# Coefficients spread into dense matrices, and the up table multiplied in whole, in a decoder layer with product-key experts

## The edit

The up rows of the four prompt tiles are no longer gathered. When a prompt tile's 128 coefficients per token are known, its keys and coefficients are transposed; for each token VectorE makes two one-hot matrices over (choice, key), one of them times the coefficient, and TensorE multiplies them into that token's 128 x 128 coefficients. ScalarE copies these out, stage by stage, and stores them in DRAM. After the fourth tile's are stored, the product runs: in eight passes of 16 blocks the up table is read once, in plain transfers of 128 rows, and each block is multiplied with the coefficients of all four tiles (which are reloaded per pass), two matmuls of 512 columns a tile, into all eight PSUM banks. The sample tile still gathers its up rows and sums them all on VectorE. All five tiles are finished at the end. Buffers move: nine slots for down rows throughout, instead of five and then eight.

```diff
+DENSE = [0, 1, 2, 3]
+S_FIRST = FIRST[SAMPLE] * TOPK
+D_SLOTS, U_SLOTS = 9, 5
+BLOCKS, BLOCK = NKEY // TOPK, TOPK
+QUADS = P // 4
+def built_from(t):
+    return TOPK * (FIRST[t] + STEPS[t] - 1) + 1
+        if _t == DENSE[-1]:
+            _at = built_from(_t) + 2 + _q // 4
+        else:
+            _at = built_from(_t) + 3 + 7 * (_q // 4) + _q % 4
+PASSES = [(_b, DENSE) for _b in range(BLOCKS)]
+DENSE_ROWS = [(_p, _b, _k, _ts) for _p, (_b, _ts) in enumerate(PASSES) for _k in range(BLOCK)]
+X_SLOTS = 6
...
             for u in range(EVENTS):
                 if u + LEAD < EVENTS:
                     down_row(u + LEAD)
-                up_row(u)
+                if u >= S_FIRST:
+                    up_row(u)
...
+            def spread(t, q):
+                n = QUADS * t + q
+                pe.wait_ge(s_hot, n + 1)
+                if n >= 2:
+                    pe.wait_ge(s_cev, n - 1)
+                for k in range(4):
+                    mm = nc.tensor.matmul(bank[6 + n % 2][:, k * P:(k + 1) * P], hots[:, n % 2, 0, k, :],
+                                          hots[:, n % 2, 1, k, :], start=True, stop=True)
+                mm.then_inc(s_cfull, 1)
+            def dense():
+                evacuated(pe, fill_base(LASTG, "query") + 2 * NH)
+                for n, (p, b, k, ts) in enumerate(DENSE_ROWS):
+                    if k == 0:
+                        pe.wait_ge(s_piece[p % 2], 16 * PIECES_BEFORE[p])
+                    if n == 0:
+                        pe.wait_ge(s_cev, QUADS * len(DENSE))
+                    slot, use, _ = X_AT[n]
+                    pe.wait_ge(s_xrow[slot], 16 * use)
+                    for t in ts:
+                        coefs = piece(p, t).rearrange("p (n i) -> p i n", i=BLOCK)[:, k, :]
...
+                        for half in range(2):
+                            mm = nc.tensor.matmul(bank[2 * t + half][:, :], coefs, x_row(slot)[:, half * 512:(half + 1) * 512],
+                                                  start=not rows_before, stop=not rows_after)
+                    mm.then_inc(s_dense, 1)
+                    yield
...
             for e in range(-LEAD, EVENTS + 1):
-                if e >= 1 and by_pe(e - 1):
-                    sum_row(e - 1)
+                if e in TURN_AT:
+                    turn_choice(TURN_AT[e])
+                for t, q in BUILD.get(e, []):
+                    spread(t, q)
...
-            fold_sums()
+            for _ in product:
+                pass
...
+            def one_hots(t, q):
...
+                for k in range(4):
+                    high, low, weight = (turned_keys[:, a, 4 * q + k:4 * q + k + 1] for a in range(3))
+                    nc.vector.tensor_scalar(hots[:, n % 2, 0, k, :], iota_f[:], low, weight, ALU.is_equal, ALU.mult)
+                    ins = nc.vector.tensor_scalar(hots[:, n % 2, 1, k, :], iota_f[:], high, None, ALU.is_equal)
+                ins.then_inc(s_hot, 1)
...
+            for order, t in enumerate([SAMPLE] + DENSE):
+                finish(order, t)
```

More of the change, by code:

```diff
@@ L70 @@
                       "weigh": TOPK * 8 - LEAD + 15}
[L73 to L106, removed]
+DENSE = [0, 1, 2, 3]
+S_FIRST = FIRST[SAMPLE] * TOPK
+S_ROWS = EVENTS - S_FIRST
+D_SLOTS, U_SLOTS = 9, 5
+def places(slot_of_row, rows):
+    uses, last, out = {}, {}, {}
+    for u in rows:
         s = slot_of_row(u)
         uses[s] = uses.get(s, 0) + 1
-        out.append((s, uses[s], last.get(s)))
+        out[u] = (s, uses[s], last.get(s))
@@ L110, in places @@
         last[s] = u
     return out
[L114 to L125, removed]
@@ L130 @@
-AHEAD = 3
+D_AT = places(lambda u: u % D_SLOTS, range(EVENTS))
+U_AT = places(lambda u: (u - S_FIRST) % U_SLOTS, range(S_FIRST, EVENTS))
+STAGE_ROW, HOT_ROW = 9, 11
+BLOCKS, BLOCK = NKEY // TOPK, TOPK
+QUADS = P // 4
+def built_from(t):
+    return TOPK * (FIRST[t] + STEPS[t] - 1) + 1
+BUILD = {}
+for _t in DENSE:
+    for _q in range(QUADS):
+        if _t == DENSE[-1]:
+            _at = built_from(_t) + 2 + _q // 4
+        else:
+            _at = built_from(_t) + 3 + 7 * (_q // 4) + _q % 4
+        BUILD.setdefault(_at, []).append((_t, _q))
@@ new lines, with stage_of @@
+TURN_AT = {built_from(_t) + 1: _t for _t in DENSE}
+BEHIND = {_t: 0 if _t == DENSE[-1] else 2 for _t in DENSE}
+TURNED_AT, SET_DOWN = {}, {}
+for _at, _t in TURN_AT.items():
+    TURNED_AT[_at + BEHIND[_t]] = _t
+for _at, _quads in BUILD.items():
+    for _t, _q in _quads:
+        SET_DOWN.setdefault(_at + BEHIND[_t], []).append((_t, _q))
+STAGES = 3
+def stage_of(t, part):
+    return 1 + part % 2 if t == DENSE[-1] else 0
+STAGE_USES = {}
+_used = [0] * STAGES
+for _t in DENSE:
+    for _part in range(BLOCKS):
+        _s = stage_of(_t, _part)
+        STAGE_USES[_t, _part] = _used[_s]
+        _used[_s] += 1
@@ new lines @@
+STAGE_TOTAL = list(_used)
+STAGE_AFTER = {_t: [sum(stage_of(_u, _p) == _s for _u in DENSE[:DENSE.index(_t) + 1] for _p in range(BLOCKS))
+                    for _s in range(STAGES)] for _t in DENSE}
+PASSES = [(_b, DENSE) for _b in range(BLOCKS)]
+DENSE_ROWS = [(_p, _b, _k, _ts) for _p, (_b, _ts) in enumerate(PASSES) for _k in range(BLOCK)]
+X_SLOTS = 6
+X_AT = places(lambda n: n % X_SLOTS, range(len(DENSE_ROWS)))
+PIECES = [0, 0]
+PIECES_BEFORE = []
+for _p, (_, _ts) in enumerate(PASSES):
+    PIECES[_p % 2] += len(_ts)
+    PIECES_BEFORE.append(PIECES[_p % 2])
@@ L295, in table_number @@
     return sum(len(tables(j)) for j in range(g)) + tables(g).index((what, kind))
[L299 to L320, removed]
+FINAL_LOADS = ("gate", "gain", "residual 0", "residual 1", "residual 2", "residual 3", "sample gate", "sample residual")
+FINAL_AT = built_from(DENSE[-1]) + 12
 def build(nc, x_prompt, x_sample, cache_k, cache_v, page_table, c_prompt, c_sample, w_ada, b_ada,
@@ L504, in chunk_place, with final_row @@
                 return wbuf[:, s]
-            first = D_EARLY + 2 * (s - NW)
+            first = D_SLOTS - 2 + 2 * (s - NW)
             return ring[:, first:first + 2, :].rearrange("p s d -> p (s d)").rearrange("p (k n) -> p k n", k=KC)
         def d_row(s):
-            return ring[:, s, :] if s < D_EARLY else wrows[:, (s - D_EARLY) * D:(s - D_EARLY + 1) * D]
+            return ring[:, s, :]
         def u_row(s):
[L512 to L521, removed]
+            return (hTf[:, 0:D], hTf[:, D:2 * D], qTf[:, 0:D], qTf[:, D:2 * D], vv[:, 4, :])[s]
+        def final_row(what):
+            return {"gate": fin[:], "gain": tab[:, 0, :], "residual 0": tab[:, 1, :], "residual 1": h2keep[:, 2, :],
+                    "residual 2": h2keep[:, 0, :], "residual 3": WsT[:].rearrange("p g t -> p (g t)"),
+                    "sample gate": sgf[0:NS, :], "sample residual": h2keep[0:NS, 1, :]}[what]
         qh = U[:, 2048:3072].rearrange("p (b a n) -> p b a n", b=2, a=2)
@@ L589, in build @@
         s_ex = sem("s_ex")
-        s_gd = [sem(f"s_gd{i}") for i in range(D_LATE)]
-        s_gu = [sem(f"s_gu{i}") for i in range(U_LATE)]
-        s_up = s_gu + s_gd
+        s_gd = [sem(f"s_gd{i}") for i in range(D_SLOTS)]
+        s_up = [sem(f"s_up{i}") for i in range(U_SLOTS)]
         s_dotted = sem("s_dotted")
@@ L596, in build @@
         s_coef = sem("s_coef")
-        s_diag = sem("s_diag")
-        s_psum = sem("s_psum")
+        s_ct = sem("s_ct")
+        s_ctv = sem("s_ctv")
+        s_hot = sem("s_hot")
+        s_cfull = sem("s_cfull")
+        s_cev = sem("s_cev")
+        s_cst = [sem(f"s_cst{i}") for i in range(STAGES)]
+        s_piece = [sem("s_piece0"), sem("s_piece1")]
+        s_xrow = [sem(f"s_xrow{i}") for i in range(X_SLOTS)]
+        s_dense = sem("s_dense")
+        s_fold = sem("s_fold")
+        s_folded = sem("s_folded")
         s_dsum = sem("s_dsum")
         s_chosen = sem("s_chosen")
-        s_comb = sem("s_comb")
-        s_xps = sem("s_xps")
         s_fin = sem("s_fin")
-        s_finu = sem("s_finu")
         s_fv, s_fs, s_fy = sem("s_fv"), sem("s_fs"), sem("s_fy")
@@ L651, in consumed, with coefs_stored, places_consumed @@
                 eng.wait_ge(s_full[f % 2], f // 2 + 1)
+        def coefs_stored(eng, t):
+            for i in range(STAGES):
+                if STAGE_AFTER[t][i]:
+                    eng.wait_ge(s_cst[i], 16 * STAGE_AFTER[t][i])
+        def places_consumed(eng, first, count):
+            for s in range(first, first + count):
+                consumed(eng, max(n for n in range(len(CHUNKS)) if CHUNK_AT[n][0] == NW + s))
         def load_scores(eng, c):
@@ L793, in _, with load_pieces, load_row @@
                 load_through("query", g, NH - 1)
+            stored_scores(sp, LASTG, NH - 1)
+            for i in range(2):
+                scored(sp, LASTG, i, NH)
+            sp.wait_ge(s_kst, 16 * TILES)
+            sp.wait_ge(s_vst, 16 * TILES)
+            sp.wait_ge(s_x1st, 16 * TILES)
+            stored = []
+            def load_pieces(p, ts):
+                b = PASSES[p][0]
+                if p >= 2:
```

(148 more changed lines are left out.)

153 lines of the change are left out of this document (59 added, 94 removed).

## The computation

```python
experts = jnp.take_along_axis(cand_e, best_j, axis=-1)      # 128 * first key + second key
gates = jax.nn.softmax(best_s, axis=-1)
act = jax.nn.gelu(jnp.einsum('nd,nhkd->nhk', xb, expert_down[experts]), approximate=False)
coef = (gates * act.astype(jnp.float32)).astype(xb.dtype)
return jnp.einsum('nhk,nhkd->nd', coef, expert_up[experts])
```

## The kernel as it stood

| what | value |
|---|---|
| median of 3 runs | 2246.42 us (2245.92 to 2254.05) |
| profiled execution's span | 2259.2 us |
| TensorE (PE) busy | 1781.4 us, 79% |
| VectorE (DVE) busy | 1544.0 us, 68% |
| ScalarE (ACT) busy | 548.8 us, 24% |
| GpSimd (POOL) busy | 1294.4 us, 57% |
| bytes moved | 843.69 MB, mean 373 GB/s |
| chain that ended last | PE 29%, DMA 25%, DVE 16%, POOL 13% |

### Its profile

One profiled execution on the slowest core, in us unless ns is written; L12 is line 12 of the kernel. 1 busy time (PEld: TensorE's weight loads), 2 busy tenths in 40 slices (PEclk: granted clock), 3 DMA queues, 4 the chain that ended last, 5 costly groups with the idle time before them and its releaser, 6 DMA issues.

```text
span 2259.2 us, 24518 instructions
## 1 busy us (share of the span) xinstructions
PE 1781.4 (79%) x7694; PEld 1199.5 (53%) x7694; DVE 1544.0 (68%) x3454; ACT 548.8 (24%) x1192; POOL 1294.4 (57%) x1196
## 2 busy tenths in 40 slices
PE   4989779899995958977889768875787777776675
PEld 2779768777874636744677237653553222322121
DVE  1221486897878677789786567778667766778874
ACT  1240113873111211254210312111222212211210
POOL 0020175755556646678754646666667777766674
PEclk9999989999998979978975769997899999999898
DMA  9998799989999989999999799999999999999997
GB/s 344 418 323 329 268 340 415 412 334 329 397 390 358 392 340 398 412 398 328 400 400 339 297 391 399 412 401 346 413 408 372 402 408 409 408 401 369 359 389 290
DMA packets 216481, 843.69 MB, mean 373 GB/s; under 512 B 26527, under 2 KB 32855, under 8 KB 194848
## 3 DMA queue, kind: packets, MB, share of 16 engines
q0 software_dynamic: 167168, 605.66, 69.4%
q1 hardware_dynamic: 35044, 215.27, 24.3%
q10 hardware_dynamic: 14140, 21.19, 2.7%
HBM read 825.22 MB, written 16.80 MB: 373 GB/s over the span
## 4 chain that ended last, share of the span: by engine, by line
PE 29%; DMA 25%; DVE 16%; POOL 13%; issue 8%; DVEq 5%; ACT 2%; ACTq 1%; POOLq 0%
DMA gather_ring<-in_expert_down,expert_numbers 16%; PE bank L932 10%; PE bank L923 8%; DMA gather_ring<-in_expert_up,expert_numbers 7%; PE bank L1278 6%; POOL gather_ring L887 6%; POOL gather_ring L868 6%; DVE gather_ring L2041 4%; DVE expert_sums L2072 3%; PE bank L1144 2%; POOL weight_chunks L868 1%; POOL v_tokens L887 1%; ACTq L1341 1%; DVE score_scratch L1945 1%; PE bank L965 1%
## 5 line engine op out<-in xcount | busy, mean ns | idle before, releaser
L868 POOL DMA_INDIRECT gather_ring<-in_expert_down,expert_numbers x510 | 598.2, 1173 | 527.7 <-DVE expert_dots L2041 274.2
L1278 PE MATMUL bank<-gather_ring,coef_diagonals 128*128 128x512 f32 (+1 forms) x1128 | 621.2, 691 | 326.8 <-DMA gather_ring<-in_expert_up,expert_numbers 210.4
L887 POOL DMA_INDIRECT gather_ring<-in_expert_up,expert_numbers x531 | 567.8, 1069 | 238.3 <-issue 143.2
L2041 DVE CUSTOM_DVE_ANT_0 gather_ring<-gather_ring,h_tiles 128x1024 f32<-128x1024 f32 x410 | 500.1, 1225 | 240.5 <-DMA gather_ring<-in_expert_down,expert_numbers 224.5
L1278 PEld LDWEIGHTS bank<-gather_ring,coef_diagonals 128*128 128x128 f32 (+1 forms) x1128 | 217.7, 208 | 646.2 <-issue 494.4
L932 PE MATMUL bank<-hT,weight_chunks 128*128 128x256 f32 (+2 forms) x1952 | 360.2, 344 | 25.9 <-ACT qT L1374 11.4
L932 PEld LDWEIGHTS bank<-hT,weight_chunks 128*128 128x128 f32 x1952 | 330.1, 197 | 69.0 <-issue 47.8
L2072 DVE SCALAR_TENSOR_TENSOR expert_sums<-gather_ring,expert_coefs,expert_sums 128x1024 f32<-128x1024 f32 x245 | 314.9, 1285 | 16.8 <-DMA gather_ring<-in_expert_up,expert_numbers 8.7
L923 PE MATMUL bank<-weight_chunks,hT 128*128 128x256 f32 x896 | 199.3, 380 | 0.0
L923 PEld LDWEIGHTS bank<-weight_chunks,hT 128*128 128x128 f32 x896 | 169.8, 191 | 31.4 <-issue 9.1
L2041 DVE CUSTOM_DVE_ANT_0 gather_ring<-gather_ring,bank 128x1024 f32<-128x1024 f32 x100 | 122.1, 1221 | 67.5 <-DMA gather_ring<-in_expert_down,expert_numbers 59.3
(11 more groups left out here) (272 smaller groups left out, 2073.2 us busy)
## 6 DMA issues: line engine op xcount, KB each, us to landing
weight_chunks<-in_w_in SPq DMA_DIRECT2D x74, 1024.0 KB
weight_chunks<-in_w_query SPq DMA_DIRECT2D x19, 1024.0 KB
gather_ring<-in_w_ada SPq DMA_DIRECT2D x14, 1024.0 KB
weight_chunks<-in_w_out SPq DMA_DIRECT2D x11, 1024.0 KB
weight_chunks<-in_w_ada SPq DMA_DIRECT2D x10, 1024.0 KB
gather_ring<-in_w_in SPq DMA_DIRECT2D x10, 1024.0 KB
weight_chunks<-in_w_branch_a SPq DMA_DIRECT2D x9, 1024.0 KB
weight_chunks<-in_w_branch_b SPq DMA_DIRECT2D x9, 1024.0 KB
```

Source lines behind the costliest of these rows:

```text
L868: pool.indirect_dma_start(out=d_row(slot), out_offset=None, in_=down, in_offset=bass.IndirectOffsetOnAxis(ap=expert[:, t, h * TOPK + k:h * ...
L887: pool.indirect_dma_start(out=u_row(slot), out_offset=None, in_=up, in_offset=bass.IndirectOffsetOnAxis(ap=expert[:, t, h * TOPK + k:h * T ...
L1278: mm = nc.tensor.matmul(bank[6 + half][0:rows, :], diag[:, n % 8, 0:rows], u_row(slot)[:, half * 512:(half + 1) * 512], start=(u == PE_TIL ...
L2041: nc.vector.tensor_tensor_reduce(out=row, in0=row, in1=x, scale=1.0, scalar=0.0, op0=ALU.mult, op1=ALU.add, accum_out=dots[:, m % 2, k:k + ...
```

## On the chip

Run time went up by 26.7%.

| | before | after |
|---|---|---|
| median | 2249.2 us | 2851.4 us (2843.0 to 2857.1, 4 runs) |
| ratio | | 1.267, 95% interval 1.2631 to 1.2708 |
| span of the profiled execution | 2259.2 us | 2849.2 us |
| TensorE busy | 1781.4 us | 2209.8 us |
| VectorE busy | 1544.0 us | 1539.2 us |

The median before is of four runs, one more than in the table ahead of the prediction. The kernel became 602 us slower. The 2615 us forecast had the side right and the time 236 us too low; the range ended at 2770 us.

A forecast was written before the change was run, and what follows sets the result against it. VectorE's work, late start and waits were taken to bound the way to 1660 us, then the unhidden product on TensorE: plus 15 us store and reload, 909 us product, 30 us finishing gives 2614 us; predicted 2615 us, range 2490 to 2770.

The forecast's parts named there:

- The product cannot hide and stands at the end: Dense product: its first row waits for the fourth tile's coefficients, near event 506 of 576; none of its 909 us hides.
- The price of a matmul: Dense product: a 256-column matmul is two records of 222 ns, so a 512-column one takes 0.89 us on TensorE.
- The small matmuls of the one-hot matrices: Building the coefficients on TensorE: 512 matmuls of 128 columns, two records of 121 ns each, 124 us.
- The sum VectorE has to do before the product: VectorE before the product: 1544 us, less 315 of sums, 66 of later dots, 25 of finishing, plus 184: 1322 us.
- the one-hot operation at 0.18 us: VectorE, building coefficients: 1,024 operations, estimated from the dot's 1.2 ns per element, 184 us in all.
- The time at which the product starts: End of coefficient building: 1550 us without waits, 1660 us with them, then 15 us for the last store and reload.
- 230 us of late start: Start of the kernel: VectorE begins working late, about 230 us, which with its 1322 us gives 1550 us.
- 110 us for all waits: Before the product: waits for choices, gathers and TensorE, as in rows after 1750 us, lift 1550 us to 1660 us.
- 15 us for the last store and reload: Between the last coefficients and the dense product: storing and reloading them adds 15 us after 1660 us.
- the transfer floor: Transfers before the product: 547 MB at 373 GB/s allow 1470 us, below VectorE's 1550 us.
- The way to the other side: Whole kernel: front and gathers pack at 1400 us, matmuls take 820 us without gaps: 2240 us; chance of faster 0.03.
- the forecast's own 45 us: Around the product: 15 us for the last store and reload, 30 us to finish and store four tiles.

## Looking back

### Why the prediction named the side and missed the size

**The product cannot hide and stands at the end: right, and the main cause of the outcome.** The forecast had 1,024 matmuls of 512 columns start only after the fourth tile's coefficients and run on TensorE alone for 909 us. They ran for 882 us in one piece, from 1939.8 to 2821.8 us. With two of its eight passes, everything else being the same, the kernel took 2196 us instead of 2851: 655 us for six passes of 110 us. Only about the first 240 us lie beside other work, the sample tile's events and finishing, which end near 2180 us.

**The price of a matmul: right, a little high.** Forecast from 256-column records at a mixed clock, 0.89 us. Measured 467 records in 200 us, 0.857 us a matmul of two records, at a granted clock of 1.00 (2.4 GHz) throughout:

```profile
2200.00:2400.00 200.00, 200.00 (x467) 137.27 (x467) 0.00 (x0) 0.00 (x0) 0.00 (x0) 1.00 0.33 118
```

The Trainium skill, in "FP8 and Floating Point Precision", section "TensorE Precision Notes", says that true float32 takes four passes through the array; four times 512 columns at 2.4 GHz is an estimate of 0.853 us, and the trace agrees. The coefficients are read as weights with a step of 16 elements. A record of such a load takes 295 ns, where in the kernel before an unstrided load for 512-column matmuls takes 217 ns (no run changed the step alone); but the loads, 603 of 881 us, stay beside the matmuls and cost the product nothing that shows.

```profile
L1380 PEld LDWEIGHTS bank<-gather_ring,kT 128*128 128x128 f32 x336 | 99.0, 295 | 45.2
...
L1278 PEld LDWEIGHTS bank<-gather_ring,coef_diagonals 128*128 128x128 f32 x968 | 195.6, 217 | 543.3 <-issue 424.2 <-ACT coef_diagonals L1614 98.9 <-ACT u_and_gv L1576 12.5
```

The small matmuls of the one-hot matrices were priced too low, at 121 ns a record and 124 us in all. They took 206 ns a record and 211 us, at a granted clock of 0.84 in the front and 0.58 behind it; about 81 us of that lie on the chain that ended last, and behind the front TensorE mostly waited for VectorE's matrices.

**The sum VectorE has to do before the product: right in total, in part by luck.** Forecast 1322 us; in the trace 51 + 929 + 349 = 1329 us up to 1930 us. One term was too small, the one-hot operation at 0.18 us, scaled from the time per element of the dot product. It takes 0.23 us, 52 us more over 1,024 operations, and the sample tile's choices that fall after that point, which the forecast had counted ahead of it, made up for most of it. The Trainium skill, in "VectorE: DVE Perf Modes", section on the TRN2 errata, says that an operation on SBUF carries a fixed cost besides its elements, and gives (N + 151) / 0.96 ns for a float32 sum of two tensors. That is an estimate of 1224 ns for 1,024 elements, and the record of the dot, which also reads two tensors, agrees with 1223 ns. The one-hot operations read one tensor. Their records, 365 and 284 ns for 128 elements, overlap, and one starts every 0.23 us; the dot's 1.2 ns an element would make 0.15 us of them, so a fixed part shows here too.

**The time at which the product starts: the step that failed.** The forecast put it at 1675 us: VectorE's sum, 230 us of late start, 110 us for all waits, and 15 us for the last store and reload. The waits were said to be as in a late stretch of the kernel before (1750 to 2050 us), in which the front (the rest of the layer for the second and third group of tiles, dealt out between the events) was over and transfers set the pace. That stretch does not give 110 us: VectorE idles 87 of its 300 us, a share by which 1322 us of work would bring 538 us of waits. The forecast also had TensorE idle there, and it is 74% busy.

The product started at 1940 us, and this 265 us is the whole miss (882 instead of 909 us and 27 instead of 30 us behind it take back 30). VectorE idled 601 us up to 1930 us, not 340: 199 us in the first 250 us, 370 us in the front, 32 us behind it. The kernel before already showed the large term: in its front, from 250 to 1714 us, VectorE idles 359 us. Making only a quarter of the one-hot matrices took 174 us off it and gained 92 us; halving the contractions of the front's projections took 269 us off TensorE and gained 124 us; both at once gained 207 us. So neither engine alone set the front's pace.

In the front itself 126 of 269, 40 of 93 and 160 of 374 us came through, a little under half each time. The front is a dealt-out list in which work passes between TensorE, VectorE, ScalarE and transfers, and it is longer than any one engine's work. Where TensorE gave up 375 us of the chain that ended last, waits for transfers took 135 us and VectorE 72 us of it back; with both reductions transfers are the largest part of that chain, 320 of 1139 us. How much of the front the transfers' own durations cost stays open, as no run changed them. Adding up one engine's busy time gave a floor, 1550 us, and the distance from the floor was not taken from the stretch where it arises.

**What became of the gathers that went.** The forecast let the transfer floor fall to 1470 us (547 MB at 373 GB/s) and took VectorE as the next bound. The 547 MB were indeed what had been moved by 1930 us, at a mean of 283 GB/s. Removing the up gathers and sums of the four tiles from the kernel before, with nothing in their place, gave 1893 us: 356 us gained, and the front still lasted until 1415 us. With the dense coefficients built, a quarter of the product and all finishings at the end, the time was 303 us longer (2196 us), and the six passes that were left took 655 us. The account is -356 + 303 + 655 = +602 us; it closes by the way it is made up, from steps between measured kernels.

**The way to the other side** in the forecast, 2240 us, needed the front and the gathers to pack at a transfer floor of 1400 us and the matmuls to take 820 us. Its sum leaves out the forecast's own 45 us for store, reload and finishing. Neither condition came true: even with fewer matmuls and fewer one-hot operations the product started after 1720 us, with the transfers 0.87 busy in the front, and at a granted clock of 1.00 the matmuls took 882 us.

### What to carry to other kernels

Before work is traded from many small pieces, spread through the kernel, to one large piece that waits for the last input, compare the large piece with what still runs beside it: here 882 us of product met about 240 us of other work. Where one saturated resource is relieved, do not take the busiest engine's sum as the new time: where engines hand pieces to each other in a fixed order, measure the idle time of each in the very stretch that is meant, and carry it over: here VectorE idled 359 us in the front before the change and 370 us after it. And a replacement by many short operations is priced by a short operation's own spacing, not by the time per element of a long one: the fixed part counts in each.

### What the runs showed of the hardware

- The granted TensorE clock follows TensorE's work. From 1600 to 1800 us, with TensorE busy 37 us of 200, it was 0.50, the 1.2 GHz level. In the product's first 20 us it was 0.86, and from there to the end 1.00, 2.4 GHz. With half the contractions taken from the front the mean clock there fell from 0.84 to 0.77 and a record of a 256-column projection rose from 394 to 429 ns, so part of the relief was lost. The Trainium skill, in "TensorE: Matmul & The Clock Gate", Part 1, says that the throttled state is the default and that activity releases it; the two stretches agree.
- Mean durations of the short VectorE operations overstate what they cost: 365 and 284 ns by the records, 0.46 us for the pair by their starts, and 174 us less busy time for 768 fewer operations.
- Weights read with a step of 16 elements had longer records (295 ns against 217 ns unstrided in the kernel before; the step was not changed alone), and beside matmuls of 512 columns, 0.43 us a record, they stayed hidden.
